# Attention and gated linear mixers of a decoder trunk: rope through projection columns, two heads at a time, two chunks at a time

### What is the reference?

```python
for layer in range(DEPTH):
    u = rmsnorm(h, attn_norm[layer])
    (mla_dq, mla_dkv, mla_kr, gla_q, gla_k, gla_v, gla_gd, gla_r,
     hgrn_q, hgrn_f, hgrn_i, hgrn_g, gate_logits) = jnp.split(u @ w_in[layer], offsets, axis=-1)
    o_mla = mla_branch(...)    # 8 heads
    o_gla = gla_branch(...)    # 4 heads
    o_hgrn = hgrn2_branch(...) # 4 heads
    gates = jax.nn.sigmoid(gate_logits).reshape(B, L, N_BRANCH, D_MODEL)
    mixed = (gates[:, :, 0] * (o_mla @ w_mla_o[layer]) + gates[:, :, 1] * (o_gla @ w_gla_o[layer])
             + gates[:, :, 2] * (o_hgrn @ w_hgrn_o[layer]))
    h = h + mixed @ w_out[layer]
    u = rmsnorm(h, ffn_norm[layer])
    h = h + (swiglu(u, ...) if layer % 2 == 0 else moe_swiglu(u, ...))

def mla_branch(...):             # per head: 64 plain columns, 32 rope columns, 64 value columns
    q = rmsnorm(x_dq) @ w_uq;  kv = rmsnorm(x_dkv) @ w_ukv
    k = concat([kv[..., :64], broadcast(x_kr)]);  v = kv[..., 64:]
    q, k = rmsnorm(q, q_norm), rmsnorm(k, k_norm)
    q, k = (concat([t[..., :64], rope(t[..., 64:], pos)]) for t in (q, k))
    return softmax(mask(q @ k.T * 96 ** -0.5)) @ v

def rope(x, pos):
    return concat([x1 * cos - x2 * sin, x1 * sin + x2 * cos])

def chunk_gated_linear_attention(q, k, v, log_g):   # GLA and HGRN2, chunks of 64 tokens
    b = cumsum(log_g, axis=2)                       # within a chunk
    a = tril(einsum(q * exp(b - b_ref), k * exp(b_ref - b)))
    d_state = einsum(k * exp(b_last - b), v)
    s_prev = scan(S -> exp(b_last) * S + d_state)
    return a @ v + (q * exp(b)) @ s_prev            # then rmsnorm per head of 128, times a silu gate
```

### What does the change do?

The rotary key's columns, and a second copy of them with its halves swapped, are put into the free columns of the `gd` tile, and the `kr` job goes. Each head's query projection likewise gets 32 swapped columns, so that rope is two products with tables (cosine or signed sine, times the norm's gain) and a sum on VectorE; the rotation step goes. The key projection makes two heads at once. The probabilities are divided by their sums before they are transposed (a new step `rc`), and two heads' values make one channel-major output in two halves of the partitions; the transposes of `ot` go. In the linear mixers the 256 tokens after the first 16 are two blocks of 128 instead of four of 64; outputs are token-major, ScalarE sums their squares, VectorE scales them, and `n` transposes them back. All dense weights come from one array `w_dense` that holds each tile as it lies in the buffer. The diff, cut to its core:

```diff
-    jobs = run("dq", 0, 1) + run("dkv", 0) + run("kr", 0) + run("gd", 0) + run("gq", 0, 1) + run("gk", 0, 1)
+    jobs = run("dq", 0, 1) + run("dkv", 0) + run("gd", 0) + run("gq", 0, 1) + run("gk", 0, 1)
...
+        if kind == "gd":
+            tile = np.zeros((D, P), np.float32)
+            tile[:, 0:16] = w[:, COL["gd"]:COL["gd"] + 16]
+            tile[:, NOPE:QK] = w[:, COL["kr"]:COL["kr"] + ROPE]
+            tile[:, QK:P] = w[:, COL["kr"] + SWAP]
+            return tile.reshape(r, P, c).transpose(1, 0, 2).reshape(P, r * c)
...
     for h in range(0, HEADS, 2):
-        for s in ("qk", "nrm", "rot", "sc", "pt", "pv"):
+        for s in ("qk", "nrm", "sc", "rc", "pt"):
             out += [(s, h), (s, h + 1)]
+        out += [("pv", h + 1)]
     return [(layer, s, i) for s, i in out + [("ot", t) for t in range(4)]]
...
+                elif name == "rc":
+                    act.wait_ge(mla_dve, N(layer, name, i, "dve"))
+                    st(A_(pr[:, p, 0:272], pr[:, p, 0:272], ACT.Copy, scale=sm[:, p, 0:1]))
+                    st(A_(pr[:, p, 272:416], pr[:, p, 272:416], ACT.Copy, scale=sm[:, p, 1:2]))
+                    A_(pr[0:META, p, 416:432], pr[0:META, p, 416:432], ACT.Copy,
+                       scale=sm[0:META, p, 2:3]).then_inc(mla_act, 1)
...
                     act.wait_ge(la_psum, N(unit, name, i, "pe"))
-
-                    if (unit, i) != (0, 0) and (unit, i) != (0, 1):
-                        before = (unit, "n", i - 2) if i >= 2 else (unit - 1, "n", heads_of(unit - 1) - 2 + i)
-                        act.wait_ge(la_dve, N(*before, "dve"))
-                    st(A_(ob[:, i % 2, :], L[:, 0:T], ACT.Copy))
-                    A_(osq[:, i % 2, :], L[:, 0:T], ACT.Square).then_inc(la_act, 1)
-                elif name == "n":
-                    act.wait_ge(la_psum, N(unit, name, i, "pe"))
-                    st(A_(rl[:, i % 2, :], L[:, 0:T], ACT.Ln, bias=eps[:, 0:1], scale=1.0 / P))
+                    for n, rows in enumerate((P, P, META)):
+                        st(A_(ob[0:rows, i % 2, n * P:(n + 1) * P], L[0:rows, n * P:(n + 1) * P], ACT.Square,
+                              accum_out=rl[0:rows, i % 2, n:n + 1]))
+                    st.wait()
+                    st(A_(rl[:, i % 2, :], rl[:, i % 2, :], ACT.Ln, bias=eps[:, 0:1], scale=1.0 / P))
                     st.wait()
                     A_(rl[:, i % 2, :], rl[:, i % 2, :], ACT.Exp, scale=-0.5).then_inc(la_act, 1)
...
+                elif kind == "gd":
+
+                    for n, t in ((0, "qn"), (1, "kn")):
+                        g_ = par[NOPE:P, layer, PCOL[t]:PCOL[t] + 1]
+                        st(TS(turn[:, n, :], C[NOPE:P, cc["cos"]], g_, None, ALU.mult))
+                    st.wait()
+                    dve.wait_ge(kr_read, layer + 1)
+                    st(TT(kr_keep[NOPE:QK, :], ps[NOPE:QK], AT_RT[NOPE:QK, 1, :], ALU.mult))
+                    TT(ptf[NOPE:QK, 0, 0:T], ps[QK:P], AT_RT[QK:P, 1, :], ALU.mult).then_inc(free, 1)
+                    drained(dve, o)
+                    st.wait()
+                    st(TT(kr_keep[NOPE:QK, :], kr_keep[NOPE:QK, :], ptf[NOPE:QK, 0, 0:T], ALU.add))
...
-
-                        st(CP(qk[NOPE:QK, p, 1, :], kr_keep[NOPE:QK, :]))
-                    else:
-                        st(CP(kr_keep[NOPE:QK, :], qk[NOPE:QK, p, 1, :]))
-                    st(CP(qk[0:NOPE, p, 1, :], Mb[0:NOPE, 0:T]))
+                        dve.wait_ge(mla_psum, N(layer, "sc", i - 2, "pe"))
+                    st(CP(qk[0:NOPE, p, 1, :], bank[5][NOPE * p:NOPE * p + NOPE, 0:T]))
+                    st(CP(qsq[NOPE:QK, p, 1, :], kr_sq))
                     st.wait()
-                    TT(qsq[:, p, 1, :], qk[:, p, 1, :], qk[:, p, 1, :], ALU.mult).then_inc(mla_dve, 1)
+                    st(TT(qsq[0:NOPE, p, 1, :], qk[0:NOPE, p, 1, :], qk[0:NOPE, p, 1, :], ALU.mult))
+                    dve.wait_ge(mla_act, N(layer, name, i, "act"))
+                    st(TT(qk[NOPE:QK, p, 0, :], Ma[NOPE:QK, 0:T], AT_RT[NOPE:QK, 0, :], ALU.mult))
+                    st(TT(ptf[NOPE:QK, p, 0:T], Ma[QK:P, 0:T], AT_RT[QK:P, 0, :], ALU.mult))
+                    st.wait()
+                    TT(qk[NOPE:QK, p, 0, :], qk[NOPE:QK, p, 0, :], ptf[NOPE:QK, p, 0:T], ALU.add).then_inc(mla_dve, 1)
...
-                elif name == "rot":
-                    dve.wait_ge(mla_psum, N(layer, name, i, "pe"))
-                    cos, sin = C[NOPE:QK, cc["cos"]], C[NOPE:QK, cc["sin"]]
-                    for t, M in ((0, Ma), (1, Mb)):
-                        st(TT(qsq[NOPE:QK, p, t, :], sin, M[NOPE:QK, 0:T], ALU.mult))
-                        st(TT(qk[NOPE:QK, p, t, :], qk[NOPE:QK, p, t, :], cos, ALU.mult))
-                    st.wait()
-                    TT(qk[NOPE:QK, p, :, :], qk[NOPE:QK, p, :, :], qsq[NOPE:QK, p, :, :], ALU.add).then_inc(mla_dve, 1)
+                    for t, n in ((0, "qn"), (1, "kn")):
+                        st(STT(qk[0:NOPE, p, t, :], qk[0:NOPE, p, t, :], gain(n, NOPE), qsq[0:NOPE, p, t, :],
+                               ALU.mult, ALU.mult))
+                    st(TT(qk[NOPE:QK, p, 0, :], qk[NOPE:QK, p, 0, :], qsq[NOPE:QK, p, 0, :], ALU.mult))
+                    TT(qk[NOPE:QK, p, 1, :], kr_keep[NOPE:QK, :], qsq[NOPE:QK, p, 1, :], ALU.mult).then_inc(mla_dve, 1)
...
                 elif name == "pt":
                     dve.wait_ge(mla_psum, N(layer, name, i, "pe"))
-                    st(E.reciprocal(sm[:, p, 0:2], sm[:, p, 0:2]))
-                    st(E.reciprocal(sm[0:META, p, 2:3], sm[0:META, p, 2:3]))
-                    st(CP(ptm[:, p, 0:256], Ma[0:META, 0:256]))
-                    CP(ptm[:, p, 256:272], Ma[0:META, 256:272]).then_inc(mla_dve, 1)
+                    CP(ptm[:, p, :], Ma[0:META, 0:T]).then_inc(mla_dve, 1)
                 elif name == "pv":
                     dve.wait_ge(mla_psum, N(layer, name, i, "pe"))
-                    dve.wait_ge(mla_dve, N(layer, "pt", i, "dve"))
-                    c = slice(i * VDIM, (i + 1) * VDIM)
-                    st(TS(otok[:, 2, c], Ma[:, 0:VDIM], sm[:, p, 0:1], None, ALU.mult))
-                    st(TS(otok[:, 1, c], Mb[:, 0:VDIM], sm[:, p, 1:2], None, ALU.mult))
-                    TS(otok[0:META, 0, c], Mb[0:META, VDIM:2 * VDIM], sm[0:META, p, 2:3], None,
-                       ALU.mult).then_inc(mla_dve, 1)
+                    CP(OT[:, i // 2, :], bank[2][:, 0:T]).then_inc(mla_dve, 1)
...
-                    m = C[0:CH, cc["cos"]].bitcast(I32)
-                    st(E.copy_predicated(AT[:, i % 2, 0:256], m[:, 0:256], L[0:CH, 0:256]))
-                    E.copy_predicated(AT[0:META, i % 2, 256:272], m[0:META, 256:272],
+                    m = C[:, cc["cmask"]].bitcast(I32)
+                    for n in range(2):
+                        st(E.copy_predicated(AT[:, i % 2, n * P:(n + 1) * P], m, L[:, n * P:(n + 1) * P]))
+                    E.copy_predicated(AT[0:META, i % 2, 256:272], m[0:META, 0:META],
                                       L[0:META, 256:272]).then_inc(la_dve, 1)
+                elif name == "o":
...
+                elif name == "o":
+                    dve.wait_ge(la_act, N(unit, name, i, "act"))
+                    for n, rows in enumerate((P, P, META)):
+                        ins = TS(ob[0:rows, i % 2, n * P:(n + 1) * P], L[0:rows, n * P:(n + 1) * P],
+                                 rl[0:rows, i % 2, n:n + 1], None, ALU.mult)
+                        if n < 2:
+                            st(ins)
+                        else:
+                            ins.then_inc(la_dve, 1)
                 elif name == "n":
-                    dve.wait_ge(la_act, N(unit, name, i, "act"))
+                    dve.wait_ge(la_psum, N(unit, name, i, "pe"))
                     g = par[:, layer, PCOL["glao" if u == 0 else "hgrno"]:][:, 0:1]
                     where = O[:, 0, i, :] if u == 0 else O[:, 1, 2 * (u - 1) + i, :]
-                    STT(where, ob[:, i % 2, :], g, rl[:, i % 2, :], ALU.mult, ALU.mult).then_inc(la_dve, 1)
+                    TS(where, L[:, 0:T], g, None, ALU.mult).then_inc(la_dve, 1)
...
                     for t in range(2):
-                        MM(Ma[0:QK, 0:T], wuq[:, t, i * QK:(i + 1) * QK], dqT[:, t, :], start=t == 0, stop=t == 1)
-                    MM(Mb[0:NOPE, 0:T], wukv[:, i * P:i * P + NOPE], dqT[:, 2, :],
-                       start=True, stop=True).then_inc(mla_psum, 1)
+                        ins = MM(Ma[:, 0:T], wuq[:, t, i * P:(i + 1) * P], dqT[:, t, :], start=t == 0, stop=t == 1)
+                    if p == 0:
+                        ins = MM(bank[5][:, 0:T], wukv[:, i * NOPE:(i + 2) * NOPE], dqT[:, 2, :], start=True, stop=True)
+                    ins.then_inc(mla_psum, 1)
...
                     pe.wait_ge(mla_dve, N(layer, "nrm", i, "dve"))
-                    R_ = C[NOPE:QK, cc["rot"]]
-                    MM(Ma[NOPE:QK, 0:T], R_, qk[NOPE:QK, p, 0, :], start=True, stop=True)
```

(161 more changed lines are left out.)

101 lines of the change are left out of this document (45 added, 56 removed).

### Where does the old version spend its time?

How to read it: one execution, slowest core, us unless ns; L and a number is a source line. 1 busy time by engine, 2 the same in 40 slices (tenths; PEclk the granted TensorE clock), 3 DMA queues, 4 the chain that set the end, 5 groups by cost and what they waited for, 6 DMA issues and landing times.

```text
span 2013.7 us, 30970 instructions
## 1 busy us (share of the span) xinstructions
PE 1962.8 (97%) x11460; PEld 1697.7 (84%) x11460; DVE 1529.0 (76%) x1872; ACT 1291.1 (64%) x1544; POOL 40.9 (2%) x42
## 2 busy tenths in 40 slices
PE   7999999999998999999899999999999999999998
PEld 6888888999997888888788888888888888888886
DVE  4848675655544858776589898998989989898897
ACT  4757474444335657666477776777777777776775
POOL 0000000200000000002000000000000000000001
PEclk9999998999999999999999999999999999999999
DMA  6424342545565424334589898998999989999994
GB/s 184 122 74 113 87 116 84 147 142 173 164 171 145 124 75 128 102 96 126 183 305 370 334 369 351 352 370 333 369 350 353 371 334 364 354 348 351 354 368 175
DMA packets 268823, 474.78 MB, mean 236 GB/s; under 512 B 10512, under 2 KB 223792, under 8 KB 225728
## 3 DMA queue, kind: packets, MB, share of 16 engines
q1 hardware_dynamic: 268736, 473.59, 67.1%
HBM read 472.51 MB, written 1.05 MB: 235 GB/s over the span
## 4 chain that ended last, share of the span: by engine, by line
PE 86%; DVE 5%; ACT 4%; issue 4%; POOL 0%; DMA 0%; DVEq 0%; ACTq 0%; SPq 0%; POOLq 0%
PE bank L1369 11%; PE bank L1371 10%; PE bank L1370 10%; PE bank L1655 8%; PE bank L1656 8%; PE bank L1660 8%; PE bank L1672 5%; PE bank L1678 5%; PE bank L1673 5%; DVE mlo L1166 2%; PE bank L1624 1%; PE bank L1554 1%; PE bank L1553 1%; PE bank L1687 1%; PE bank L1364 1%
## 5 line engine op out<-in xcount | busy, mean ns | idle before, releaser
L1166 DVE TENSOR_TENSOR mlo<-mraw,mhi 128x2048 fp32r<-128x2048 f32 x283 | 642.3, 2288 | 71.3 <-ACT mhi L775 70.3
L775 ACT ACTIVATE mhi<-mraw 128x2048 fp32r<-128x2048 f32 x283 | 539.6, 1915 | 103.6 <-PE bank L1660 53.0
L1369 PE MATMUL bank<-UH,hi 128*128 128x272 f32 (+1 forms) x1392 | 429.1, 308 | 13.0 <-DVE UL L854 8.6
L1371 PE MATMUL bank<-UH,lo 128*128 128x272 f32 (+1 forms) x1392 | 406.6, 292 | 0.0
L1370 PE MATMUL bank<-UL,hi 128*128 128x272 f32 (+1 forms) x1392 | 405.3, 291 | 0.0
L569 ACT ACTIVATE hi<-raw 128x1024 fp32r<-128x1024 f32 (+1 forms) x222 | 231.7, 1044 | 123.9 <-PE bank L1371 123.8
L1655 PE MATMUL bank<-mhi,xh 128*128 128x512 f32 x768 | 303.8, 396 | 2.2 <-DVE xl L1251 2.2
L1656 PE MATMUL bank<-mhi,xl 128*128 128x512 f32 x768 | 300.3, 391 | 0.0
L1369 PEld LDWEIGHTS bank<-UH,hi 128*128 128x128 f32 x1392 | 269.0, 193 | 29.3 <-issue 21.3
L841 DVE TENSOR_TENSOR lo<-raw,hi 128x1024 fp32r<-128x1024 f32 (+1 forms) x222 | 268.5, 1222 | 32.2 <-ACT hi L569 31.8
L1370 PEld LDWEIGHTS bank<-UL,hi 128*128 128x128 f32 x1392 | 269.9, 194 | 2.0 <-issue 0.5
(11 more groups left out here) (350 smaller groups left out, 2721.5 us busy)
## 6 DMA issues: line engine op xcount, KB each, us to landing
mraw<-in_w_exp SPq DMA_DIRECT2D x336, 1024.0 KB, 4.8
raw<-in_w_in SPq DMA_DIRECT2D x114, 512.0 KB, 3.8
raw<-in_w_ff_gate SPq DMA_DIRECT2D x22, 512.0 KB, 3.8
raw<-in_w_ff_up SPq DMA_DIRECT2D x22, 512.0 KB, 3.8
raw<-in_w_out SPq DMA_DIRECT2D x16, 512.0 KB, 4.0
raw<-in_w_ff_down SPq DMA_DIRECT2D x16, 512.0 KB, 3.9
raw<-in_w_gla_o SPq DMA_DIRECT2D x8, 512.0 KB, 3.4
raw<-in_w_hgrn_o SPq DMA_DIRECT2D x8, 512.0 KB, 3.4
```

The source lines that it names most:

```text
L775: A_(mhi[k % MHI][:], mraw[k % MRAW][:], ACT.Copy).then_inc(mhi_made, 1)
L1166: TT(mlo[k % MRAW][:], mraw[k % MRAW][:], mhi[k % MHI][:].bitcast(F32), ALU.subtract).then_inc(mlo_made, 1)
L1369: MM(ps, h, xh_, start=first, stop=False)
L1371: return MM(ps, l, xh_, start=False, stop=last)
```

### How long did it take before?

| | |
|---|---|
| time, median of 3 | 2020.01 us (2013.38 to 2024.51) |
| the profiled execution | 2015.61 us, span 2013.7 us |
| PE busy | 1962.8 us (97%), 11460 instructions |
| VectorE (DVE) busy | 1529.0 us (76%) |
| ScalarE (ACT) busy | 1291.1 us (64%) |
| granted TensorE clock, mean | 0.983 |
| the chain that ended last | PE 86%, DVE 5%, ACT 4%, issue 4% |
| longest wait of PE in total | 8.6 us, for the split of the normed activations (L854) |

### What was predicted before the run?

TensorE was taken to bound the mixers; savings from removed products, transposes and side steps summed to near 70 us, less some 8 us for new waits, giving 1957 us, range 1932 to 1986.

### Faster or slower?

Faster: a run takes 3.3% less time than it did.

The kernel after takes 1952.79 us (median of 4 runs, 1949.72 to 1955.25) beside 2021.67 us for the kernel before (median of 4): a ratio of 0.9672, 95% interval 0.965 to 0.9694. The forecast of 1957 us is met. Its parts are not: TensorE's time fell by 24 us more than forecast, and new waits took 23 us more.

A forecast was written before the change was run, and what follows sets the result against it.

The forecast's parts named there:

- That TensorE bounds the mixers, so removed matmuls shorten the span: Layer 0 mixers: TensorE busy 335.33 of 340 us, so a removed matmul should shorten the span by its holding time.
- The sum of the removed work, put near 70 us: Both layers' mixers: TensorE savings counted by starts in the chain, near 70 us before some 8 us for new waits.
- rotation: Attention: two products of about 0.5 us per head go, 1.0 us for each of 16 heads, 16 us.
- the `kr` job: Both layers: 24 matmuls of 0.13 us go, 3.1 us, twice, 6 us.
- output steps: Linear heads: seven products instead of nine, 3.22 us down to 2.2 us, 16 us over 16 heads.
- paired key projection, transposes, restarts of the stream: Mixers: paired keys and fewer transposes about 15 us; some 40 fewer side steps delaying the stream 8 us, partly counted already.
- The term for the values: Attention, probabilities times values: six products per pair instead of twelve, 3.76 us down to 2.3 us, 12 us over 8 pairs.
- That the clock does not enter: Mixers' sum: savings counted from starts in the chain, with no term for TensorE's granted clock.
- That new waits cost some 8 us: Mixers: some 8 us taken off the savings, as the output's path to its transpose now goes through ScalarE then VectorE.
- the output steps' path to the norm: Linear heads: output reaches its transpose through ScalarE and then VectorE, the reason given for some 8 us of new waits.
- That it ends near 2035 us if the longer chains stop TensorE for over 2 us at each of 32 heads: Slower case: output to norm and scores to the new division stop TensorE over 2 us per head, about 2035 us.

### Why the time was forecast well and two of its steps were not

**The main cause.** TensorE had less to do and kept its clock. In the two layers its busy time fell by 94 us: some 79 us of work that went, and 15 us that the low clock no longer took. New waits of 31 us took part of it back, and 63 us of span went. What decides whether the removed work shows in the time is the form of the linear mixers' output products. In the kernel before each head had eight products of 64 columns, half of them over 64 rows only; an output step held TensorE for 3.1 us, and seven times its clock fell to half in or just behind one, with no idle time on the engine. The change makes them six products of 128 columns, a step takes 1.89 us, and no low stretch follows one any more.

With the linear mixers' part alone the kernel took 1975.65 us, ratio 0.980: 22 us of work and 17 us of low clock went. With attention's part, the `kr` job and the weight array alone it took 2018.98 us, ratio 1.0009: 59 us of work went, but the mixers lost 47.8 us to the low clock instead of 18.8 us, and some 32 us of waits came. So the work adds up, 22 and 59 us beside 79, and the times do not. All together give 0.9672, so the rest of the change is worth about 1.3%, some 26 us, once the narrow products are gone, and nothing while they stand.

That the form does it is shown by adding products that nothing reads to each output step: with eight narrow ones the kernel after took 2034.40 us, with twelve of 128 rows by 128 columns and the same holding time 1997.62 us, beside 1952.79 us without, and the mixers lost 42.7 and 3.4 us to the low clock.

**That TensorE bounds the mixers, so removed matmuls shorten the span:** right for the whole change, where 94 us of PE's busy time and 63 us of span went, and with shorter loads alone nothing changed (ratio 0.9996, 0.9976 to 1.0015). It does not hold for any matmul taken alone: the 59 us that went without the linear part shortened nothing.

**The sum of the removed work, put near 70 us:** close, at some 79 us. The clock's share of the 94 us is 15.4 us (18.8 us lost in the mixers before, 3.4 us after), and the rest is work. From start to start in PE's timeline, at full clock and with waits taken off: rotation 16.5 us (16 forecast), the `kr` job 6 us (6), output steps 19.5 us (16), values 18.9 us (12). The other 18 us (paired key projection, transposes, restarts of the stream; forecast as 15 and part of 8) were not measured piece by piece. The term for the values was mis-sized: six products per pair were put at 2.3 us and take 1.41 us. They go in turn to the two halves of the output partitions. In a row, at the 0.22 us that a product of 128 columns took when twelve were added to each output step, their 1312 columns would take 2.3 us, an estimate. The Trainium skill's TensorEngine Tiling (Array Packing), Key Properties, says that such tiles can run in parallel, and that a change of tiling mode drains the engine. The trace agrees with both: in the output step two products with 64-column weights, one for each half, take 0.37 us where two full ones in a row take 0.45 us; and a full product takes 0.42 us there, between products of the other mode, and a narrow one that alternates with one of another row count 0.35 us, beside 0.22 us for a full one in a row. No run put the halves one after the other.

**That the clock does not enter:** this was silent in the sum and wrong. It gave 15 us that were not forecast. The low stretches stood in the profile before: 0.95 in the very stretch of layer 0 that the prediction quotes, and 0.51 for 14 us behind one output step. The Trainium skill's TensorE: Matmul & The Clock Gate, Part 1, says that a monitor gates the array's clock by how busy it has lately been, with half rate as the state of an idle array. The trace has those two levels, and low stretches behind real waits as well, the last two in the mixers of the kernel after among them (waits of 1.29 and 2.05 us). But the other falls came while the profile showed PE busy throughout. That need not be against the page, as a record counts as busy for all of its length, and a narrow product ran for 0.35 us where a full one of twice its columns took 0.22 us; what it shows is that a busy record is no sign that the clock is safe.

**That new waits cost some 8 us:** missed, they cost 31 us. About 8 us of it is one wait at the end of layer 0's channel mixer, 10.8 us where it was 2.95 us, as the removal of a job moved three small loads ahead of a weight tile that ScalarE needs early. With those loads one job later the wait was 2.9 us and the time 1944.92 us. The rest, 23 us in the mixers, is spread over many waits of about 1 us, 2.1 us at most, for VectorE and ScalarE. With the linear part alone the mixers' waits stayed about as before, so they come with attention's: the forecast named the output steps' path to the norm, and that path alone did not cause them.

**That it ends near 2035 us if the longer chains stop TensorE for over 2 us at each of 32 heads:** this did not come, as all new waits come to about 1 us per head. The price was wrong too: with 70 us of work gone, 2 us per head gives some 2014 us, and 2035 us takes 2.7 us per head.

**How the forecast held all the same:** by luck. 24 us more of PE time went than forecast (94 against 70) and 23 us more of waits came (31 against 8). The two errors cancel.

**What stays open:** why the clock fell more behind the same output steps when only attention's part was in (ten stretches with PE busy, 34.1 us, where seven took 18.8 us before; five more, 13.7 us, followed its new waits); and which trait of the narrow products counts: their 64 columns, their 64 rows, the alternation of the two, or the smaller work that they do in the same time.

### What carries over to other kernels?

Read the granted clock in short stretches ahead of any sum, and look whether a wait stands ahead of each low one: a low stretch on an engine that never idles points at the products just ahead of it, and there a wider form was worth more than its own time. A job removed from a software pipeline shifts all that is placed by job number, loads included, so look at what now stands in the queue ahead of the next tile. Where two parts of a change share an engine's clock, measure each alone; their savings of work added up here (22 and 59 us beside 79), their savings of time did not.

### What did the runs show of the hardware?

TensorE's clock fell to 1.2 GHz with PE busy for all of the 3 us before and the 14 us behind, after fp32 products of 64 columns. Such falls, with PE busy ahead of them, stand in the mixers of every kernel with these products: seven in the kernel before, ten with the weight array alone, ten with attention's part alone, ten with eight narrow products added per output step. Without them there is none: the kernel after, the linear part alone, the kernel with twelve wide products added and the one with the small loads later have two, one, two and three low stretches, each behind a wait of 1.3 to 2.1 us. Equal holding time in products of 128 rows by 128 columns left the clock at 2.4 GHz there: the mixers lost 3.4 us to the low clock instead of 42.7 us.
